# Two transformer blocks on one core: inputs loaded first, sixteen u tiles ahead of the experts, and a gate tile in the stage of the latent norms

**Profile.** One profiled execution on the slowest core, in us unless ns is written; L12 is line 12 of the kernel. 1 busy time (PEld: TensorE's weight loads), 2 busy tenths in 40 slices (PEclk: granted clock), 3 DMA queues, 4 the chain that ended last, 5 costly groups with the idle time before them and its releaser, 6 DMA issues.

```text
span 5014.7 us, 66337 instructions
## 1 busy us (share of the span) xinstructions
PE 4802.7 (96%) x27081; PEld 4079.2 (81%) x27081; DVE 3070.4 (61%) x5114; ACT 1872.7 (37%) x2812; POOL 1304.4 (26%) x1011
## 2 busy tenths in 40 slices
PE   7999999998999999999899999999999899989999
PEld 7888888788979898997678887888888678767787
DVE  4545455689947999996543535356666534445555
ACT  3444422233943333333442425232223443342332
POOL 1111000036944767763220013100000210130000
PEclk8999999999999999999899999999999999999999
DMA  4111124422567999995102110213322111212222
GB/s 165 51 47 61 42 76 151 166 88 76 219 226 280 366 362 356 361 344 182 53 24 69 39 64 28 89 68 118 110 111 102 45 56 63 73 34 101 92 93 76
DMA packets 161532, 642.52 MB, mean 128 GB/s; under 512 B 13888, under 2 KB 64080, under 8 KB 110672
## 3 DMA queue, kind: packets, MB, share of 16 engines
q1 hardware_dynamic: 116752, 473.48, 26.2%
q0 software_dynamic: 42400, 161.66, 8.6%
q10 hardware_dynamic: 2080, 3.15, 0.2%
HBM read 596.04 MB, written 36.70 MB: 126 GB/s over the span
## 4 chain that ended last, share of the span: by engine, by line
PE 83%; DVE 9%; ACT 3%; DMA 2%; issue 2%; POOL 1%; SPq 0%; DVEq 0%; ACTq 0%; POOLq 0%
PE banks L282 69%; PE banks L3175 3%; PE banks L3293 2%; DVE oa L2406 2%; PE banks L3266 2%; DVE low L231 1%; PE banks L1050 1%; ACT P L3210 1%; DMA X<-ctxT_in 1%; ACT high L216 1%; PE banks L408 1%; PE banks L361 1%; PE banks L982 1%; PE banks L1041 1%; DVE nt L533 1%
## 5 line engine op out<-in xcount | busy, mean ns | idle before, releaser
L231 DVE TENSOR_TENSOR low<-raw,high 128x2048 fp32r<-128x2048 f32 (+3 forms) x331 | 729.8, 2206 | 651.6 <-ACT high L216 635.5
L282 PE MATMUL banks<-UH,high 128*128 128x512 f32 (+2 forms) x2816 | 1042.3, 370 | 32.8 <-DVE UL L523 12.8
L282 PE MATMUL banks<-UH,low 128*128 128x512 f32 (+2 forms) x2816 | 1014.0, 360 | 0.0
L282 PE MATMUL banks<-UL,high 128*128 128x512 f32 (+2 forms) x2816 | 1013.5, 360 | 0.0
L216 ACT ACTIVATE high<-raw 128x2048 fp32r<-128x2048 f32 (+3 forms) x341 | 620.0, 1819 | 693.6 <-PE banks L282 325.5
L282 PEld LDWEIGHTS banks<-UH,high 128*128 128x128 f32 (+1 forms) x2816 | 532.5, 189 | 139.8 <-issue 50.6
L282 PEld LDWEIGHTS banks<-UH,low 128*128 128x128 f32 (+1 forms) x2816 | 533.2, 189 | 87.3
L282 PEld LDWEIGHTS banks<-UL,high 128*128 128x128 f32 (+1 forms) x2816 | 533.4, 189 | 78.9 <-issue 1.2
L282 PE MATMUL banks<-UpH,high 128*128 128x384 f32 (+1 forms) x1152 | 402.5, 349 | 7.1 <-POOL low L244 5.0
L282 PE MATMUL banks<-UpH,low 128*128 128x384 f32 (+1 forms) x1152 | 395.8, 344 | 0.0
L282 PE MATMUL banks<-UpL,high 128*128 128x384 f32 (+1 forms) x1152 | 395.6, 343 | 0.0
(11 more groups left out here) (452 smaller groups left out, 9725.5 us busy)
## 6 DMA issues: line engine op xcount, KB each, us to landing
raw<-uT_in SPq DMA_DIRECT2D x64, 1024.0 KB, 6.2
raw<-ev_in SPq DMA_DIRECT2D x64, 1024.0 KB, 7.9
raw<-up_in SPq DMA_DIRECT2D x44, 1024.0 KB, 4.8
raw<-ada_in SPq DMA_DIRECT2D x40, 1024.0 KB, 4.8
gd<-stage SPq DMA_DIRECT2D x12, 2048.0 KB, 7.2
gt<-gd SPq DMA_DIRECT2D x32, 768.0 KB, 13.3
side<-ada_in SPq DMA_DIRECT2D x24, 1024.0 KB, 9.7
raw<-gate_in SPq DMA_DIRECT2D x24, 1024.0 KB, 4.8
```

The costliest lines, as they stand in the source:

```text
L231: v.e.tensor_tensor(k.low[j % RAW][:, 0:w], k.raw[j % RAW][:, 0:w], k.high[i % SPL][:, 0:w].bitcast(F32), ALU.subtract).then_inc(*v.inc("w ...
L282: ins = pe.e.matmul(out, x, y, start=start and i == 0 and j == 0, stop=stop and i == n - 1 and j == 2)
```

**Starting point.**

| | us |
|---|---|
| median of 3 runs | 5018.48 (5017.82 to 5022.23) |
| the profiled execution | 5016.35, its span 5014.7 |
| TensorE busy | 4802.7 (96%) |
| VectorE, ScalarE, GpSimd busy | 3070.4, 1872.7, 1304.4 |
| weight-product line L282 in the chain that ended last | 69% |
| DMA | 642.52 MB, mean 128 GB/s |

**Computes.**

```python
def first_block(...):                       # modulation, mixers, then PEER
    mod = split(silu(c) @ ada_w + ada_b, 6) # also for c_ctx
    t = mixer_inputs(modulate(rmsnorm(x), mod[0], mod[1]), w_in, ...)   # also for ctx
    x = x + mod[2] * mixer_output(t, ...)
    x = x + mod[5] * peer(modulate(rmsnorm(x), mod[3], mod[4]), wq, k1, k2, u, v)

def peer(h, wq, k1, k2, u, v):              # 8 heads, top 16 of 128 x 128 experts
    q = h @ wq                              # scores, top 16 + top 16, top 16 of the 256 pairs
    act = gelu(h @ u[expert].T)
    return (softmax(top_scores) * act) @ v[expert]

def second_block(...):                      # two layers; 512 tokens and 256 context tokens
    c_q, c_kv, k_rope = split(u @ w_in)     # the latent attention: branch b
    q = rms_norm(c_q, g_cq) @ w_uq
    kv = rms_norm(c_kv, g_ckv) @ w_ukv
    gates = sigmoid(u @ w_gate + b_gate)    # three branches of 1024 columns
    out = sum(gates * (y_branch @ w_branch)) @ w_o
```

**Patch.**

`NE` goes from 14 to 16, and the u tiles are computed in the order 2, 3, ..., 15, 1, 0: ten ahead of the choice, four in the spread, two behind it. GpSimd makes the low parts of `wq` tiles 2 and 3 and of twelve of the u tiles. The wait for `cb` and the loads of the side tiles move back in the expert stage. At the start SyncE's queue loads the inputs ahead of the modulation tiles, and all sixteen column blocks of the modulation come from TensorE: a tile's eight blocks are multiplied by a padded 32-column weight in four column groups, copied out, and summed and turned by a product with `pick`. In stage `down` of both layers, the first gate tile of the latent branch is computed between the norms and stored to memory; it is read back for the merge, the second gate tile takes the place of the first in the attention, and the merge computes two.

```diff
-NE = 14
-SPREAD_U = (9, 10, 11, 12)
-EARLY_LOW = {("u", n) for n in range(NE) if n not in (5, 7, 11, 13)}
+NE = 16
+U_ORDER = tuple(range(2, NE)) + (1, 0)
+SPREAD_U = (10, 11, 12, 13)
+EARLY_LOW = {("wq", 2), ("wq", 3)} | {("u", U_ORDER[c]) for c in (0, 1, 2, 3, 4, 5, 6, 7, 8, 9, 10, 12)}
...
 def setup_sp(k):
     sp = k.sp
     sp.e.dma_start(k.cf[:], k.dram["cf"]).then_inc(*sp.inc("c_in", 0, by=16))
+    sp.e.dma_start(k.X[:, :, 0:TX], k.dram["xT"]).then_inc(*sp.inc("x_in", "x", by=16))
+    sp.e.dma_start(k.X[:, :, TX:T], k.dram["ctxT"]).then_inc(*sp.inc("x_in", "ctx", by=16))
     for t in range(NFIRST):
-        sp.e.dma_start(k.first_cols[t][:], k.dram["adan"][t]).then_inc(*sp.inc(f"cols_in{t}", t, by=16))
-        sp.e.dma_start(k.first_rows[t][:], k.dram["ada"][t]).then_inc(*sp.inc(f"rows_in{t}", t, by=16))
-    fill_raw(k, 2)
+        if t == NFIRST - 2:
+            fill_raw(k, 2)
+        sp.e.dma_start(k.first[t][:], k.dram["adan"][t]).then_inc(*sp.inc(f"first_in{t}", t, by=16))
     for d in range(2):
         sp.e.dma_start(k.score[d][:], k.dram["causal"][d]).then_inc(*sp.inc("causal_in", d, by=16))
     fill_raw(k, RAW)
...
 def setup_act(k):
     a = k.act
-    a.e.dma_start(k.X[:, :, 0:TX], k.dram["xT"]).then_inc(*a.inc("x_in", "x", by=16))
-    a.e.dma_start(k.X[:, :, TX:T], k.dram["ctxT"]).then_inc(*a.inc("x_in", "ctx", by=16))
...
+def broadcast_pe(k, i):
...
+    pe.wait_ge("setup", ("cdg", i))
+    if i:
+        pe.wait_ge("silu", ("c", i - 1, 0))
+        pe.wait_ge("silu", ("c", i - 1, 1))
+    for j in range(4):
+        ins = pe.e.matmul(k.B[j], k.ones[:], k.cdg[:, 4 * j:4 * j + 4, :].rearrange("p a b -> p (a b)"), start=True, stop=True)
+        if j % 2:
+            ins.then_inc(*pe.inc("mm", ("c", i, j // 2)))
+
...
+def first_bank(k, t):
+    return k.B[6 + t % 2][:, 0:256]
+
+def first_tile_pe(k, t):
+
+    pe, tile = k.pe, view(k.first[t][:], KC)
+    pe.wait_ge("setup", "cpad")
+    pe.wait_ge(f"first_in{t}", t)
+    if t >= 2:
+        pe.wait_ge("first_rows", t - 2)
+    for kk in range(KC):
+        g = 32 * (kk % 4)
+        ins = pe.e.matmul(first_bank(k, t)[g:g + 32, :], k.cpad[:, kk, :], tile[:, kk, :], start=kk < 4, stop=kk >= 4,
+                          skip_group_check=True)
+    ins.then_inc(*pe.inc("mm", ("first_rows", t)))
+
+def first_turn_pe(k, t):
+
+    pe = k.pe
+    pe.wait_ge("setup", "pick")
+    pe.wait_ge("first_rows", t)
+    if t == 0:
+        pe.wait_ge("silu", ("c", 1, 1))
+    for c in (2 * t, 2 * t + 1):
+        ins = pe.e.matmul(k.B[3][:, 2 * c:2 * c + 2], k.four[:, 128 * c:128 * c + 128], k.pick[:], start=True, stop=True)
+    ins.then_inc(*pe.inc("mm", ("first_cols", t)))
+
 def first_pe(k):
-    pe = k.pe
-    cf = k.cf[:].rearrange("p (i r c) -> p i r c", i=2, r=2)
-    for t in range(NFIRST):
-        pe.wait_ge(f"cols_in{t}", t)
-        pe.wait_ge("silu", ("c", 0, 0))
-        tile = view(k.first_cols[t][:], KC)
-        for i in range(2):
-            c = 2 * t + i
-            for kk in range(KC):
-                ins = pe.e.matmul(k.B[0][:, 2 * c:2 * c + 2], tile[:, kk, 128 * i:128 * i + 128], cf[:, 0, :, kk],
-                                  start=kk == 0, stop=kk == KC - 1)
-            ins.then_inc(*pe.inc("mm", ("first_cols", c)))
-    pe.wait_ge("silu", ("c", 1, 0))
-    pe.wait_ge("silu", ("c", 1, 1))
-    norm_mod_pe(k, k.n1)
+    pe, s = k.pe, k.n1.s
+    broadcast_pe(k, 0)
+    first_tile_pe(k, 0)
+    first_tile_pe(k, 1)
+    broadcast_pe(k, 1)
+    for t in range(2, NFIRST):
+        first_tile_pe(k, t)
+        first_turn_pe(k, t - 2)
+        if t == 5:
...
+        if t >= 5:
+            keep_clock(k, k.B[0], 2)
+    first_turn_pe(k, NFIRST - 2)
+    first_turn_pe(k, NFIRST - 1)
+    keep_clock(k, k.B[0], 2)
     pe.mark("first")
...
-    for c in range(KC):
-        square_act(k, k.n1.s, c, k.X[:, c, :])
...
+    for t in range(3, 6):
+        rows(t)
+    root_act(k, s)
     fill_hi(k, ahead(k, 0))
+    rows(6)
+    rows(7)
     norm_mod_act(k, k.n1)
     a.mark("first")
...
 def first_dve(k):
     v = k.dve
-    v.wait_ge("silu", ("c", 0, 1))
-    for t in range(NFIRST):
-        v.wait_ge(f"rows_in{t}", t)
-        dots_dve(k, k.dots1, k.first_rows[t], t, t, k.MOD[0], ("tile", t))
-    bias_dve(k, k.MOD[0], vec(k, "ada_b"), 0, 8, ("first", 4 * NFIRST - 1), "first")
-    v.wait_ge("mm", ("first_cols", KC - 1))
-    v.e.tensor_tensor(k.MOD[0][:, 8:16, :], k.B[0][:, 0:16].rearrange("p (c r) -> p c r", r=2), spread(vec(k, "ada_b")[:, 8:16], 2),
+    root_dve(k, k.n1.s)
+    fill_lo(k, ahead(k, 0))
+    v.wait_ge("mm", ("first_cols", NFIRST - 1))
+    v.e.tensor_tensor(k.MOD[0][:, 0:16, :], k.B[3][:, 0:32].rearrange("p (c r) -> p c r", r=2), spread(vec(k, "ada_b")[:, 0:16], 2),
                       ALU.add).then_inc(*v.inc("ada_add", "scale"))
     v.wait_ge("ada_add", "scale")
     scale_dve(k, k.sc1, k.MOD[0][:, 8:16, :], vec(k, "norm_mix_g"), "b1")
-    root_dve(k, k.n1.s)
     v.wait_ge("scale", "b1")
-    fill_lo(k, ahead(k, 0))
     norm_mod_dve(k, k.n1)
     v.mark("first")
...
+    pe.wait_ge("early", (6, 1))
+    early_pe(k, 9)
     pe.wait_ge("own_x", 0)
-    pe.wait_ge("early", (6, 0))
+    pe.wait_ge("early", (7, 1))
...
-EARLY_BANKS = (2, 0, 2, 0, 2, 0, 6, 2, 0, 6, 6, 6, 6, 6)
+EARLY_BANKS = (2, 0, 2, 0, 2, 0, 6, 2, 0, 6, 6, 6, 6, 6, 6, 0)
+CHOICE_BANKS = (4, 5, 2)
...
 def early_pe(k, n):
 
-    u = view(take(k, ("u", n)), KC)
+    u = view(take(k, ("u", U_ORDER[n])), KC)
     for i in range(2):
         project(k, k.B[EARLY_BANKS[n] + i][:, 0:TD], u, KC, 128 * i, k.U2, DENSE).then_inc(
-            *k.pe.inc("mm", ("u", n, i), *([("tile", u.j)] if i else [])))
+            *k.pe.inc("mm", ("u", U_ORDER[n], i), *([("tile", u.j)] if i else [])))
...
     for h in range(9):
         if h >= 2:
             pick(g, k, h - 2, 0)
-        if 2 <= h < 8:
-            early_low_pool(k, h - 2 if h < 7 else 6)
+        if h < 2:
+            early_low_pool(k, h + 2, "wq")
+        for c in ((), (), (0,), (1,), (2,), (3,), (4, 5), (6, 7), (8,))[h]:
+            early_low_pool(k, c)
         if h >= 2:
             pick(g, k, h - 2, 1)
         if h < 8:
             sums_pool(k, h)
             steps_pool(k, h)
-    early_low_pool(k, 8)
     early_low_pool(k, 9)
     early_low_pool(k, 10)
...
         if unit_at(q):
             n, i, kk = unit_at(q)
             if i == 0 and kk == 0:
-                u = view(take(k, ("u", n)), KC)
-            if kk == 0 and n > SPREAD_U[0]:
+                u = view(take(k, ("u", U_ORDER[n])), KC)
+            if kk == 0:
                 pe.wait_ge("early", (n - 1, i))
             ins = project_part(k, k.B[6 + i][:, 0:TD], u, KC, 128 * i, k.U2, DENSE, kk, KC)
             if kk == KC - 1:
-                ins.then_inc(*pe.inc("mm", ("u", n, i), *([("tile", u.j)] if i else [])))
+                ins.then_inc(*pe.inc("mm", ("u", U_ORDER[n], i), *([("tile", u.j)] if i else [])))
     pe.mark("spread")
     pe.wait_ge("early", (SPREAD_U[-1], 1))
+    early_pe(k, NE - 2)
+    pe.wait_ge("staged", TD // 4 - 5)
     early_pe(k, NE - 1)
 
...
     a = k.act
     a.after("spread", "pe", "dve", "pool")
     turn_act(k)
-    early_act(k, NE - 1)
     a.wait_ge("stored0", TD // BT - 2)
+    early_act(k, NE - 2)
+    turn_act(k)
     a.wait_ge("stored1", TD // BT - 1)
...
             for i in range(2):
-                if n < NE:
-                    a.wait_ge("early", (n, i))
-                    u = early_part(k, n, i)
+                c = U_ORDER.index(n) if n < NE else NE
+                if c < NE - 1:
+                    a.wait_ge("early", (c, i))
+                    u = early_part(k, c, i)
                 else:
                     a.wait_ge("mm", ("u", n, i))
-                    u = parted(n, k.B[i][:, 0:TD])
+                    u = parted(c, k.B[i][:, 0:TD])
...
 def experts_dve(k):
     v = k.dve
     v.after("spread", "pe", "act", "pool")
-    v.wait_ge("cb_in", 0)
+    turn_dve(k)
     turn_dve(k)
...
             if t is not None:
+                v.wait_ge("cb_in", 0)
                 v.wait_ge(f"side_in{t % 2}", t)
                 dots_dve(k, k.dots3, k.side[t % 2], t, t, k.MOD[1], ("side", t), range(0, 1))
...
     load_gates(k, 0)
     sp.wait_ge("cs2", "out")
     sp.e.dma_start(k.cb2[:], k.dram["cs2"]).then_inc(*sp.inc("cb_in", 0, by=16))
-    load_side(k, 0)
-    load_side(k, 1)
     load_gates(k, 1)
-    turn_sp(k)
+    turn_sp(k, 2)
     for n in range(NT + 1):
         if NE <= n < NT:
             turn_sp(k)
         if n:
             turn_sp(k)
             m = n - 1
+            if m == 1:
+                sp.wait_ge("gelu", (1, 1))
+                load_side(k, 0)
+                load_side(k, 1)
...
+def early_back_pool(k, A):
+    g = k.pool
+    g.wait_ge("mm", (A.tag, "s", A.last(2), 1))
+    g.wait_ge("xs", ("gate", A.l))
+    for i in range(2):
+        g.e.dma_start(A.sg[i][:, 0:A.qw], k.dram["gs"][:, i, 0:A.qw]).then_inc(*g.inc("xs", ("back", A.l), by=16))
```

(154 more changed lines are left out.)

54 lines of the change are left out of this document (31 added, 23 removed).

**After the run.** Run time went down by 1.0%.

The kernel after takes 4969.22 us (median of 4 runs, 4966.03 to 4975.04) against 5020.35 us before: 0.9899 of the time, 95% interval [0.9882, 0.9916], 51 us less. Its profiled execution took 4969.76 us with a span of 4968.4 us, which is 46.3 us shorter than the span before. TensorE is busy for 4786.7 us (96%), GpSimd for 1330.2 us instead of 1304.4 us, and the weight-product line is again 69% of the chain that ended last.

The account below looks back on a forecast made before the run. TensorE, busy for 96% of the span, was taken to bound the kernel. Start 15, experts 15, low parts 4 and gates 11 summed to 45 us less: 4973 us, between 4950 and 4997 us.

Parts of the forecast that it names:

- The start: Inputs loaded first at the kernel's start: first weight product at about 50 us, 21 us earlier if data bounds it; 15 us taken.
- the retrieval part: Retrieval to experts: 15 us from moving two u tiles out of the TensorE-bound stage, 4 us from low parts taken off VectorE.
- the gates: Latent norms: gate tiles of 16.8 and 11.2 us move there from the merges; 11 us gained after the round trip through memory.
- The doubt whether the eight modulation tiles would run one after the other: Start: one after the other, 55 us from 10 us on and nearly no gain; overlapping column groups, first product at about 50 us.
- the eighth modulation tile would end last: Start: with the inputs first the norm's statistics are done early, and the eighth modulation tile ends last.
- The experts: Two u tiles of about 8.4 us each leave the TensorE-bound stage: 16.8 us less work, 15 us after some remaining idle time.
- 4 us from the low parts: Retrieval: low parts taken from VectorE give 4 us.
- the second tile would fill the idle time behind the spread: One u tile of about 8.4 us goes behind the spread, where TensorE stood until 1396.16 us behind cb load and tile split.
- the two windows of 19 us and 16 us: Stretches taken for the latent norms, 19 us and 16 us, about half of it true TensorE work.
- the 7 and 6 us that were to be filled: Latent norms: idle time of 7 us and 6 us that the moved gate tiles would fill.
- The other side: GpSimd holds up u tiles and choice, and the start's eight tiles run serially at low clock: 5032 us; chance of slower 0.04.

**Why the prediction was right, and where its steps missed.**

The forecast was 4973 us, 45 us less, and 51 us were measured (46 us between the profiled runs). The main cause is the two gate tiles, one in each layer: their products went out of stages that TensorE bounds into the latent norms, where it had idled and run at half clock. With that part undone the kernel took 4995.69 us instead of 4969.22 us, 26.5 us. The start gave 16.6 us by the traces, and the retrieval part only 3 to 6 us (3.3 us between the traces, 6.1 us between medians when it was undone). The total was near, but of its three parts only the start was sized well: the retrieval part, forecast at 19 us with the low parts, fell short by 13 to 16 us, and the gates, forecast at 11 us, went beyond by 12 to 16 us. That the two cancelled is luck.

**The start, forecast 15 us.** Measured 16.6 us at the first `wq` product. The idea was right: the inputs landed too late, and putting their two loads first, with nothing else changed, already took the kernel from 5018.09 to 5005.81 us and the first weight product from 71.36 to 58.71 us. The doubt whether the eight modulation tiles would run one after the other was settled by the trace after: a tile's eight products of 256 columns took 1.07 us (started at 29.93, 31.47, 33.01 us and so on), while two unpacked products of 256 columns took 1.03 us, so eight would have needed about 4.1 us one after another. The four column groups overlap. That agrees with the Trainium skill's page "TensorE: Matmul & The Clock Gate", Part 3, by which small products whose outputs lie in different column groups run at the same time. The step that missed is that the eighth modulation tile would end last. Its products were done at 41.8 us. ScalarE's copies of the last two tiles stood in order behind the rounding of the third weight tile, whose load was issued at 18.84 us, behind the modulation tiles, and landed 27.1 us later. With the copies put ahead of that wait, and VectorE's low part of that tile behind the norm, the first weight product came at 47.15 us instead of 52.80 us; the median, 4966.19 us, does not show it.

**The experts, forecast 15 us and 4 us from the low parts.** The saving of work was sized right: from the first v product to the end of the experts 960.8 us passed instead of 975.2 us, 14.4 us less, which is two u tiles of 8.35 us each (48 products, in the trace of the kernel that issues the v tile's load earlier) less one new wait of 2.3 us, for the high part of an activation near 1512 us. The tile ahead of the choice cost nothing there: the choice came 1.7 us sooner, counted from the first `wq` product. The step that failed is that the second tile would fill the idle time behind the spread. It did not: the stretch from the last gate store's issue to the first v product grew from 17.7 to 25.7 us, and TensorE's wait in it stayed at 10 us (10.0 before, 9.7 after). With two u tiles behind the spread the v tile comes one place later in the stream; its load stood in SyncE's queue behind the wait for the last store and behind the loads of gates and `cb`, was issued at 1371.36 us and took 11.2 us, and ScalarE waited for it ahead of the first gelu. With that load issued ahead of the store's wait, the stretch fell to 19.0 us and the wait to 3.0 us; the medians, 4968.39 and 4969.22 us, do not show it. With the whole retrieval part undone the kernel took 4975.33 us, and the trace shows the same balance: 12.5 us lost over the experts and 1.6 us up to the choice, 8.4 us won back ahead of the first v product and 2.4 us in the spread. The 4 us from the low parts were wrong as well: the retrieval gained 1.7 us up to the choice, and the spread, from the choice to the last store, lost 3.1 us. VectorE, which has most of the chain there, made four low parts of 2.3 us each instead of three; that this is the cause was not tried alone.

**The gates, forecast 11 us.** Measured 23.5 us by the leads (14.2 us in layer 0, 9.3 us in layer 1), 26.5 us by undoing it. The step that failed is the reading of the place: the two windows of 19 us and 16 us, from 2905 and from 4317 us in the kernel before, were taken for the latent norms, but hold the norm of the differential attention's output (the chain has `y L3612` in both), which the change doesn't touch. In them TensorE idled for 4.3 and 3.4 us; the 7 and 6 us that were to be filled come out only if the time lost to the clock is counted too, and the busy time, scaled by the granted clock, is some 60% of the windows, not half. The latent norms of layer 0 begin at 2423 us, and from there to 2441 us the clock was lower and the waits longer: 0.50 for 18 us, with TensorE busy for 10.9 us. An estimate of the room, from these figures: 7.1 us of idle time and, since twelve products that took 2.94 us there took 1.34 us at a clock of 1.00, half of the 10.9 us, 12.5 us in all. With products of the gate tile between the norms the granted clock was 1.00 from 2397 to 2424 us, and the stage grew by only 4.3 us (54.9 to 59.2 us) for 17.0 us of new products, in layer 1 by 1.8 us for 11.2 us. So 12.7 us of the products in layer 0 cost nothing, close to the estimate; how much of that is idle time and how much is clock was not separated. Moving the same products behind both norms brought idle time and half clock back and cost 22.3 us, of which 10.8 us and 4.7 us lie in the two stages by the traces. That kernel, with the new order of the norms and the shorter merge, was only 4.2 us faster than the one without any gate change. So where the products stand is the gain, and neither the new order nor the shorter merge alone. The Trainium skill's page "TensorE: Matmul & The Clock Gate", Part 1, has activity release a throttle that halves the clock. The windows here agree: 0.50 in the norms before, and after 0.61 for 4 us behind a wait of 1.5 us, then 1.00 with products between them.

**The other side**, GpSimd holding up u tiles and choice, did not come: GpSimd made 13 low parts instead of 10 between 1050 and 1400 us (60.0 against 46.4 us), and the choice came 1.7 us sooner.

What stays open: the new wait of 2.3 us in the experts was seen and not isolated, and profiled runs differ by several microseconds in stretches that no kernel changed: from the latent merge of layer 0 to the down stage of layer 1 the eight traces have 1162.5 to 1169.1 us. So no gain under 5 us is shown by a median here, and the 3 us of the retrieval part rest on traces.

**What to carry to other kernels.**

Find the stage of a window by the lines and tiles in it before it is used as a price, and read its idle time and its granted clock beside its busy time. Work put into a gap is free only if what ends the gap does not move with it: look at the next load behind it in the in-order queue, and at the engine that waits for that load ahead of other work. When a sum comes out right, check each term against the trace; here two large errors cancelled.

**What the runs showed of the hardware.**

- Four column groups with 32 weight columns each gave eight float32 products of 256 columns in 1.07 us, nearly four times the pace of unpacked ones (1.03 us for two).
- A load of 0.5 MB took 27.1 us to land when it was issued at 18.84 us behind modulation tiles of 1 MB each in the same queue; meanwhile the core's DMA engines moved 417 GB/s. The median of the eight loads of that kind in the kernel after was 3.6 us.
- The same twelve products of a latent norm took 2.94 us in the kernel before, at a granted clock of 0.50, and 1.34 us in the kernel after, at 1.00.
- A dot product of 128x1024 values on VectorE took 1.2 us, and 2.7 to 2.8 us where GpSimd's additions of 128x768 values ran beside it, in the kernel with only the inputs put first. What couples them was not tried.
- The same 48 statistic products behind the differential attention of layer 0 took 5.29 us in the profiled kernel before, at a granted clock of 0.98, and 7.11 to 7.96 us in the seven other kernels, whose program is the same there; in the kernel after the granted clock over them was 0.65. In the chains, before and after:

```profile
2905.02 5.29 PE banks L361 x48
```

```profile
2868.20 7.79 PE banks L360 x48
```

Why the clock fell within them in one run and behind them in the other was not isolated. The difference is of the size of the smaller effects tried here.
